# A conv and top-k attention layer: the order of index scores, conv taps, norm and pointwise product is rearranged

## What was changed

Fourteen taps of VectorE's chunk leave the stretch ahead of the attention and go into its ticks; that chunk is now 3, not 2. ScalarE makes 74 of its 93 taps, not 62, ahead of the attention, and the rest in ticks 0 to 18, not 8 to 38. Reciprocal and scaling come one tick earlier. The index scores are cut in groups with u and g products between them. The norm starts at tick 29, not 42, one chunk per tick, and its four variance products take one tick each. The pointwise product moves from behind the attention into ticks 48 to 51, and the first output products from ticks 34 and 38 to 43 and 45. The output products of a block are now made whole, block by block. The transposes for the next layer follow one block earlier.

```diff
@@ -2115,19 +2115,24 @@
 ATTEND = [(t, h0, g) for t, g in ((0, 4), (1, 2), (2, 1), (3, 1)) for h0 in range(0, 8, g)]
 TICKS = 2 * (len(ATTEND) - 1) + 11
 GC_AT = {1: 0, 5: 1, 10: 2, 24: 3}
-OUT_AT = {34: 0, 38: 1}
-
-PROD_AT, TAPS = 8, 14
-TAP_SETS = {1: (14, 18), 5: (18, 22), 10: (22, 26), 24: (26, 31)}
+OUT_AT = {43: 0, 45: 1}
+PW_AT = {48: 0, 49: 1, 50: 2, 51: 3}
+SILU_AT = {44: ("yc", (0, 1, 2)), 45: ("yc", (3,)), 46: ("gc", (0, 1)), 47: ("gc", (2,)), 48: ("gc", (3,))}
+
+TAP_SETS = {1: (0, 6), 5: (6, 12), 10: (12, 18), 13: (18, 19), 15: (19, 20), 17: (20, 21), 19: (21, 22), 21: (22, 23),
+            23: (23, 24), 24: (24, 30), 26: (30, 31)}
+PROD_AT, PRODS = 0, 74
 EARLY = (0, 1, 2, 3)
 HT_BANKS = ((6, 7), (0, 1), (2, 3), (0, 1))
 C_BANKS = ((6,), (7,), (2,), (3,))
 CT_BANKS = ((0,), (1,), (6,), (7,))
-U_BANKS = ((4,), (4,), (5,), (4,))
-G_BANKS = ((5,), (6,), (7,), (6,))
-LN_AT = {"mu": 42, "sub": 43, "var": 46, "rstd": 48, "scale": 49}
-
-POOLED, OWN = (0, 1, 3), 2
+U_BANKS = ((4,), (4,), (4,), (6,))
+G_BANKS = ((5,), (7,), (7,), (7,))
+IS_BANKS = (0, 1, 2, 3, 6)
+LN_AT = {"mu": 29, "rstd": 40}
+SUB_AT, VAR_AT, SCALE_AT = 30, 35, 41
+
+POOLED, OWN = (0, 1, 2), 3
 SUM_BANK = 5
 
 
...
@@ -2176,6 +2181,20 @@
     i = product(pe, b, [(k.YT2[:, 4 * half + c, t * 128:(t + 1) * 128], w[:, c, n * 512:(n + 1) * 512]) for c in range(4)],
                 bool(half), not half)
     i.then_inc(*(k.pe.step("o2 attention", l, t, n) if half else k.pe.step("o2", l, t, n)))
+
+
+def pe_out_full(k, pe, l, t, n, among):
+    B, R = k.banks, k.ring
+    b = B.take(pe, k.dve, "o2", l, t, n, among=among)
+    for half in (1, 0):
+        w = R.at((f"w2_out{l}", half), 4, 1024)
+        pe.wait_ge(*R.landed((f"w2_out{l}", half)))
+        i = product(pe, b, [(k.YT2[:, 4 * half + c, t * 128:(t + 1) * 128], w[:, c, n * 512:(n + 1) * 512]) for c in range(4)],
+                    bool(half), not half)
+        if half:
+            i.then_inc(*k.pe.step("o2 attention", l, t, n))
+        else:
+            i.then_inc(*k.pe.step("o2", l, t, n))
 
 
 def pe_attend(k, pe, l):
@@ -2225,18 +2244,19 @@
             product(pe, b, [(R.at(("gc", l), 8, 512)[:, c, f * 128:(f + 1) * 128], k.HT[:, c, :])
                             for c in range(8)]).then_inc(*P.step("gc2", l, f))
         if tick == LN_AT["mu"]:
-            b = B.take(pe, V, "mu", l, among=EARLY)
+            b = B.take(pe, V, "mu", l, among=(6, 7))
             pe.wait_ge(*V.done("tap", l, OWN, 30))
             pe.wait_ge(*k.pool.done("sum", l, POOLED[2], 30))
             product(pe, b, [(k.C("mean"), k.YC[:, f, :]) for f in range(4)]).then_inc(*P.step("mu", l))
-        if tick == LN_AT["var"]:
-            b = B.take(pe, V, "var", l, among=EARLY)
+        if VAR_AT <= tick < VAR_AT + 4:
+            t = tick - VAR_AT
+            b = B.at("var", l) if t else B.take(pe, V, "var", l, among=(6, 7))
             pe.wait_ge(*A.done("ysq", l, 3))
-            for t in range(4):
-                i = product(pe, b[:, t:t + 1], [(k.PADC[:, f, t * 128:(t + 1) * 128], k.C("mean", 0, 1)) for f in range(4)])
-            i.then_inc(*P.step("var", l))
+            i = product(pe, b[:, t:t + 1], [(k.PADC[:, f, t * 128:(t + 1) * 128], k.C("mean", 0, 1)) for f in range(4)])
+            if t == 3:
+                i.then_inc(*P.step("var", l))
         if tick == LN_AT["rstd"]:
-            b = B.take(pe, V, "rstd", l, among=EARLY)
+            b = B.take(pe, V, "rstd", l, among=(6, 7))
             pe.wait_ge(*k.pool.done("root", "var", l))
             for t in range(4):
                 i = product(pe, b[:, t * 128:(t + 1) * 128], [(k.var[:, t:t + 1].broadcast_to([128, 128]), k.ident)])
@@ -2244,6 +2264,13 @@
         if tick in OUT_AT:
             pe.wait_ge(*V.done("uv", l, 0, 1))
             pe_out_part(k, pe, l, 0, OUT_AT[tick], 1, (6, 7))
+        if tick in PW_AT:
+            f = PW_AT[tick]
+            pe.wait_ge(*R.landed(("w_pw2", l)))
+            b = B.take(pe, V, "pw", l, f, among=EARLY)
+            pe.wait_ge(*A.done("yc", l, 3))
+            product(pe, b, [(R.at(("w_pw2", l), 4, 512)[:, c, f * 128:(f + 1) * 128], k.YC[:, c, :])
+                            for c in range(4)]).then_inc(*P.step("pw", l, f))
 
 
 def pe_layer(k, pe, l):
...
@@ -2276,12 +2303,18 @@
         b = B.take(pe, A, "qi", l, f, among=EARLY)
         product(pe, b, [(w[:, c, f * 128:(f + 1) * 128], k.CQ[:, c, :]) for c in range(2)]).then_inc(*P.step("qi", l, f))
     pe.wait_ge(*V.done("cT", l, 3))
-    for t in (3, 2, 1):
-        pe_index_scores(k, pe, l, t)
+    pe_index_scores(k, pe, l, 3, range(8))
+    pe_index_scores(k, pe, l, 2, range(3))
+    pe_glu(k, pe, l, 1, "u")
+    pe_index_scores(k, pe, l, 2, range(3, 8))
+    pe_glu(k, pe, l, 1, "g")
+    pe_index_scores(k, pe, l, 1, range(5))
+    pe_glu(k, pe, l, 2, "u")
+    pe_index_scores(k, pe, l, 1, range(5, 8))
     B.lend(SUM_BANK, V, "is", l, 23)
-    for f in (1, 2, 3):
-        pe_glu(k, pe, l, f, "u")
-        pe_glu(k, pe, l, f, "g")
+    pe_glu(k, pe, l, 2, "g")
+    pe_glu(k, pe, l, 3, "u")
+    pe_glu(k, pe, l, 3, "g")
     pe.wait_ge(*R.landed(("ga", l)))
     for f in range(4):
         pe_by_feature(k, pe, ("ga2", l, f), A, R.at(("ga", l), 8, 512), f, k.HT, EARLY)
@@ -2291,25 +2324,15 @@
         b = B.take(pe, A, "qq", l, h, among=(4, 5, 6, 7))
         product(pe, b, [(w[:, c, h * 128:(h + 1) * 128], k.CQ[:, c, :]) for c in range(2)]).then_inc(*P.step("qq", l, h))
     pe_attend(k, pe, l)
-    for t in (1, 2):
+    pe.wait_ge(*V.done("pw", l, 3))
+    for n in range(2):
+        pe_out_part(k, pe, l, 0, n, 0, None)
+    for t in (1, 2, 3):
         pe.wait_ge(*V.done("uv", l, t, 1))
         for n in range(2):
-            pe_out_part(k, pe, l, t, n, 1, (2 * t - 2, 2 * t - 1))
-    w = R.at(("w_pw2", l), 4, 512)
-    pe.wait_ge(*R.landed(("w_pw2", l)))
-    pe.wait_ge(*A.done("yc", l, 3))
-    for f in range(4):
-        b = B.take(pe, V, "pw", l, f, among=(4, 5))
-        product(pe, b, [(w[:, c, f * 128:(f + 1) * 128], k.YC[:, c, :]) for c in range(4)]).then_inc(*P.step("pw", l, f))
-    pe.wait_ge(*V.done("uv", l, 3, 1))
-    for n in range(2):
-        pe_out_part(k, pe, l, 3, n, 1, (4, 5))
-    pe.wait_ge(*V.done("pw", l, 3))
-    for t in range(4):
-        for n in range(2):
-            pe_out_part(k, pe, l, t, n, 0, None)
-        if l == 0 and t > 1:
-            pe_ht(k, pe, 1, t - 2)
+            pe_out_full(k, pe, l, t, n, (2 * t - 2, 2 * t - 1))
+        if l == 0:
+            pe_ht(k, pe, 1, t - 1)
 
 
 def pe_row_sum(k, pe, t):
...
@@ -2454,31 +2480,41 @@
     for i, dst, gain in ((0, k.CQ[:, 0, :], k.P(f"qg{l}", 0, 1)), (2, k.KV, k.P(f"kvg{l}"))):
         act.wait_ge(*P.done("cT", l, i))
         act.e.activation(dst, B.at("cT", l, i), ACT.Identity, scale=gain, bias=0.0).then_inc(*A.step("cT", l, i))
+    taps = iter(range(93))
+
+    def tap(n):
+        for _ in range(n):
+            act_tap(k, act, l, next(taps))
+
+    def score(lo, hi):
+        for n in range(lo, hi):
+            act_index_score(k, act, l, n)
+            if n % 2:
+                tap(1)
+
     act_glu(k, act, l, 0)
     for f in range(4):
         act_copy(k, act, k.QI[:, f, :], B.at("qi", l, f), "qi", l, f)
-        act_tap(k, act, l, f)
-    for n in range(24):
-        act_index_score(k, act, l, n)
-        if n % 2:
-            act_tap(k, act, l, 4 + n // 2)
-    for i in range(16, 62):
-        act_tap(k, act, l, i)
-        if i in SIGMOID_AFTER:
-            act_glu(k, act, l, SIGMOID_AFTER[i])
-        if i in GATE_AFTER:
-            act_ga(k, act, l, GATE_AFTER[i])
-    act_ga(k, act, l, 3)
+        tap(1 + f % 2)
+    score(0, 16)
+    tap(2)
+    act_glu(k, act, l, 1)
+    score(16, 21)
+    tap(3)
+    score(21, 24)
+    tap(5)
+    act_glu(k, act, l, 2)
+    tap(14)
+    act_glu(k, act, l, 3)
+    for f in range(4):
+        tap(6)
+        act_ga(k, act, l, f)
     for h in range(8):
         act.wait_ge(*P.done("qq", l, h))
         act.e.activation(k.QQ[l][:, h, :], B.at("qq", l, h), ACT.Copy, scale=128 ** -0.5).then_inc(*A.step("qq", l, h))
+        tap(1)
+    assert next(taps) == PRODS
     act_attend(k, act, l)
-    for f in range(4):
-        act.wait_ge(*(V.done("ln", l, f) if f < 3 else V.done("rstd", l)))
-        act.e.activation(k.YC[:, f, :], k.YC[:, f, :], ACT.Silu, scale=k.P(f"lng{l}", f, f + 1),
-                         bias=k.P(f"lnb{l}", f, f + 1)).then_inc(*A.step("yc", l, f))
-    for f in range(4):
-        act.e.activation(k.GC[:, f, :], k.GC[:, f, :], ACT.Silu).then_inc(*A.step("gcs", l, f))
     for t in range(4):
         for n in range(2):
             act.wait_ge(*P.done("o2", l, t, n))
...
@@ -2588,20 +2622,19 @@
                 *V.step("tap", l, f, j))
 
 
-def dve_index_scores(k, dve, l, t):
+def dve_index_scores(k, dve, l, lo, hi):
     V = k.dve
-    nk = (t + 1) * 128
-    S = k.banks.views[SUM_BANK][:, 0:nk]
-    for h in range(8):
-        n = 8 * (3 - t) + h
```

(111 more changed lines are left out.)

## The computation

```python
h = rmsnorm(x, g_pre[l]) * (1 + scale) + shift
u_val, u_gate, g_conv, c_q, c_kv, k_idx, w_idx, g_attn = split(h @ w_in[l])
# conv branch, 512 channels
a = u_val * sigmoid(u_gate)
y = causal_depthwise_conv(a, conv_w, width=31) + conv_b
y_conv = (silu(layernorm(y)) @ w_pw2) * silu(g_conv)
# attention branch: an indexer picks 128 keys per query, 8 heads share one latent key/value
q, q_idx = rms(c_q) @ w_uq, rms(c_q) @ w_qidx            # 8 heads of 128, 8 heads of 64
score = sum_h w_idx[:, h] * relu(q_idx[:, h] @ k_idx.T)   # causal; the best 128 keys are kept
p = softmax(q @ kv.T / sqrt(128) + bias(distance))        # over the kept keys
y_attn = ((p @ kv) @ w_uv) * silu(g_attn)
y = concat(y_conv, y_attn) @ w_out
x = x + gate * rmsnorm(y, g_post[l])
```

## Where the time went without the edit

| | us |
|---|---|
| median of 3 runs | 1755.41 (1754.64 to 1760.36) |
| the profiled execution: time, span | 1756.53, 1755.0 |
| TensorE (PE) busy, share of the span | 1610.8, 92% |
| VectorE (DVE) busy | 721.9, 41% |
| ScalarE (ACT) busy | 477.8, 27% |
| GpSimd (POOL) busy | 362.4, 21% |
| granted TensorE clock, mean | 0.955 |

### One profiled run, no edit

How to read it: one execution, slowest core, us unless ns; L and a number is a source line. 1 busy time by engine, 2 the same in 40 slices (tenths; PEclk the granted TensorE clock), 3 DMA queues, 4 the chain that set the end, 5 groups by cost and what they waited for, 6 DMA issues and landing times.

```text
span 1755.0 us, 15347 instructions
## 1 busy us (share of the span) xinstructions
PE 1610.8 (92%) x5808; PEld 788.1 (45%) x5808; DVE 721.9 (41%) x1529; ACT 477.8 (27%) x980; POOL 362.4 (21%) x348
## 2 busy tenths in 40 slices
PE   7999999999999699988888788899989999999998
PEld 4434456644554333333333333444455454445553
DVE  3846535254252322110110110549774143987622
ACT  2022242101121110000000001566366134635621
POOL 4700000001000111110211110148143012832500
PEclk9999999999999799989898898999999999999999
DMA  9511032456264599999999998602102130020101
GB/s 333 192 48 49 0 120 96 147 203 237 72 238 199 218 405 403 405 403 407 408 402 399 408 415 353 226 1 72 72 1 91 53 109 1 15 106 24 49 1 48
DMA packets 72401, 325.98 MB, mean 186 GB/s; under 512 B 10458, under 2 KB 13682, under 8 KB 59904
## 3 DMA queue, kind: packets, MB, share of 16 engines
q1 hardware_dynamic: 64976, 310.23, 45.5%
q0 software_dynamic: 6144, 10.52, 1.8%
q10 hardware_dynamic: 1200, 4.17, 0.6%
HBM read 320.60 MB, written 12.68 MB: 190 GB/s over the span
## 4 chain that ended last, share of the span: by engine, by line
PE 70%; DMA 21%; DVE 5%; ACT 2%; issue 1%; POOL 0%; POOLq 0%; SPq 0%; DVEq 0%; ACTq 0%
PE bank L190 66%; DMA arena<-in_w 16%; DMA arena<-x_rows,arena 3%; PE bank L2200 1%; DVE arena L2660 1%; DMA x_rows<-arena 1%; ACT arena L2375 1%; DVE arena L2647 1%; DMA arena<-in_x 0%; DVE arena L2662 0%; PE bank L929 0%; PE bank L680 0%; PE bank L2147 0%; PE bank L592 0%; DMA y_rows<-arena 0%
## 5 line engine op out<-in xcount | busy, mean ns | idle before, releaser
L190 PE MATMUL bank<-arena 128*128 128x512 f32 (+10 forms) x4944 | 1509.1, 547 | 85.7 <-DMA arena<-in_w 51.5
L190 PEld LDWEIGHTS bank<-arena 128*128 128x128 f32 (+5 forms) x4944 | 685.5, 176 | 842.3 <-issue 785.0
L2822 POOL TENSOR_TENSOR arena<-arena 128x512 f32<-128x512 f32 x180 | 198.8, 1104 | 205.7 <-ACT arena L2428 188.3
L1834 DVE SCALAR_TENSOR_TENSOR arena<-arena,bank 64x512 f32<-64x512 f32 x32 | 24.0, 750 | 317.4 <-ACT arena L1247 317.4
L1891 POOL TENSOR_TENSOR arena<-arena 128x1 f32<-128x1 f32 (+2 forms) x44 | 34.1, 775 | 566.5 <-DVE arena L1282 342.0
L2428 ACT ACTIVATE arena<-arena 128x512 f32<-128x512 f32 x180 | 126.7, 724 | 19.0 <-POOL arena L2822 18.9
L1013 ACT COPY arena<-bank 128x512 f32<-128x512 f32 (+3 forms) x115 | 61.1, 538 | 233.4 <-PE bank L190 130.7
L1247 ACT ACTIVATE arena<-bank,arena 64x512 f32<-64x512 f32 x32 | 21.9, 683 | 363.8 <-PE bank L190 363.8
L1912 POOL DMA_INDIRECT y_rows<-arena x32 | 32.3, 1011 | 409.0 <-ACT arena L1258 222.2
L1294 DVE SCALAR_TENSOR_TENSOR arena<-arena 128x512 f32<-128x512 f32 x84 | 78.4, 933 | 2.7
L1827 DVE TENSOR_TENSOR arena<-bank,arena 128x512 f32<-128x512 f32 x32 | 22.1, 692 | 105.8 <-PE bank L929 105.7
(11 more groups left out here) (268 smaller groups left out, 895.8 us busy)
## 6 DMA issues: line engine op xcount, KB each, us to landing
arena<-in_w SPq DMA_DIRECT2D x96, 2048.0 KB, 40.6
arena<-in_w_in SPq DMA_DIRECT2D x15, 2048.0 KB, 9.2
arena<-in_w_ada SPq DMA_DIRECT2D x12, 2048.0 KB, 8.6
arena<-in_w_out SPq DMA_DIRECT2D x6, 2048.0 KB, 7.9
arena<-in_w_xk SPq DMA_DIRECT2D x2, 2048.0 KB, 9.8
arena<-in_w_xv SPq DMA_DIRECT2D x2, 2048.0 KB, 11.0
arena<-in_w_xq SPq DMA_DIRECT2D x2, 2048.0 KB, 10.0
arena<-in_w_xo SPq DMA_DIRECT2D x2, 2048.0 KB, 9.1
```

The source lines that it names most:

```text
L190: i = pe.e.matmul(o, l, r, start=first and j == 0, stop=last and j == len(pairs) - 1)
L2822: pool.e.tensor_tensor(yc, yc, k.prod[l][n % 4], ALU.add).then_inc(*k.pool.step("sum", l, f, j))
```

## On the chip

New time over old: 0.994, so faster.

The changed kernel took 1745.78 us, median of 8 runs (1740.28 to 1746.89), beside 1755.03 us for the kernel before (1752.79 to 1760.36). The ratio is 0.994 with an interval of 0.9929 to 0.9952: 0.6% faster, 9.3 us by the medians and some 10.5 us by the ratio. The profiled execution took 1742.52 us, its span is 1741.0 us.

A forecast was written before the change was run, and what follows sets the result against it. The prediction took TensorE to set the time in both layers, so only its idle time could be won: 8 us at the index scores plus 10 us in the attention, 18 us, to 1737 us, range 1725 to 1751 us.

The forecast's parts named there:

- The attention: TensorE's transposes wait 18.4 us for VectorE's scaling; one tick earlier removes over half; 5 us per layer net, 10 in all.
- The index scores: TensorE idles among 24 heads paced by ScalarE; u and g products between groups win 4 us per layer, 8 in all.
- The taps: Middle attention ticks: VectorE carries one more tap in seven ticks, losing no time only where it had slack; no separate size.
- Norm, pointwise and output products: Last attention ticks: pointwise product fills gaps of one group's chain; middle ticks lose output products as filler; no separate size.
- The other side: In the ticks, taps and bunched work delay TensorE about 1 us in 28 steps; near 1765 us; slower: chance 0.07.

## Review

### Why the prediction was right in time and wrong in its sum

**The time.** Forecast were 1737 us, 1725 to 1751 us, and faster; measured were 1745.78 us beside 1755.03, a ratio of 0.994 (0.9929 to 0.9952). The main cause is the reciprocal and scaling of the probabilities one tick earlier: made alone in the kernel before, it took the time to 1742.72 us beside 1754.38, a ratio of 0.9931 (0.9912 to 0.9949). That is as much as the whole change; all the rest of it nets nothing beside it. The changed kernel with the scaling put back to its old tick was not run, so it is shown that this edit alone is enough for the win, and not that the rest could win nothing without it. The forecast gain of 18 us was nearly twice the measured one; the range held it.

**The attention, forecast as 10 us in all.** The forecast said that TensorE's transposes wait 18.4 us for the scaling and that one tick earlier should remove more than half of that. As a step this was right and too cautious: with that edit alone the waits for the scaling fell to 2.4 us, and in the second layer the stretch from the first transposes to tick 24 fell from 32.6 to 28.8 us, the rest from 124.9 to 121.7 us. VectorE had its work in the wrong order: mask and maximum of a newer group, which TensorE did not need yet, stood ahead of the scaling that it stood waiting for. As a term of the sum, net of what the taps cost, the 10 us failed: in the changed kernel the early ticks became 5.0 us longer over both layers and all behind tick 24 became 5.5 us shorter, so 0.5 us is left of 10. The reason is with the taps below.

**The index scores, forecast as 8 us in all.** This step failed as a term that could be added. The idle time among the scores was there, and the groups took it away: up to the attention the changed kernel is 4.0 and 5.9 us shorter in the two layers, more than forecast. About half of that is TensorE's clock, which the forecast had named, and not idle time: in the 10 us behind the scores the kernel before was granted 0.83 of the clock in the first layer and 0.66 in the second, which took some 1.7 and 3.4 us, and the changed kernel was granted the whole clock. But the forecast added the term to the attention as if they were independent. With the groups VectorE ends the best keys (the last line of their search is L2623 before, L2656 after) 110 us after the layer's transposes, not 101 us, while TensorE is at the attention 4 to 6 us earlier. The slack of VectorE, 5.7 us idle ahead of its first addition in the attention (L2638), was the price. Before, with fourteen taps between the two lines:

```profile
1564.70 0.30 DVE L2623 TENSOR_SCALAR arena<-arena 128x256 f32<-128x256 f32 x1
...
1581.36 0.70 DVE L2638 TENSOR_TENSOR bank<-bank,arena 128x512 f32<-128x512 f32 x1 [5.67 <-PE bank L190]
```

and after, without taps between them:

```profile
1565.63 0.29 DVE L2656 TENSOR_SCALAR arena<-arena 128x256 f32<-128x256 f32 x1
1567.46 0.70 DVE L2671 TENSOR_TENSOR bank<-bank,arena 128x512 f32<-128x512 f32 x1 [1.53 <-PE bank L190]
```

With the groups alone in the kernel before, the taps still ahead of the attention, the time was 1759.94 us beside 1753.28, a ratio of 1.0036 (1.0023 to 1.0049): slower.

**The taps, forecast to cost time only where VectorE had no slack.** It had none: VectorE was busy 13.00 of 13.00 us between ticks 13 and 23 of the changed kernel, and behind six taps of 6.78 us the scaling came so late that TensorE stopped for 3.3 us in each layer. The clock paid too: over the 17.5 us behind that stop TensorE was granted 0.90 of its clock, some 1.7 us, and in the early ticks of the kernel before 1.00. Of the 2.6 us that these ticks became longer in the second layer, this is the larger part; idle time grew only from 4.4 to 5.3 us. Leaving thirteen taps per layer out of the changed kernel won some 10 us (1732.33 us beside 1753.28, a ratio of 0.9882, 0.9862 to 0.9902, for 0.994). But putting fourteen taps back ahead of the attention lost the whole win (1753.17 us beside 1753.28, a ratio of 0.9993, 0.9979 to 1.0007), since there they make VectorE late for the first groups: TensorE waits 10.4 us for two scalings. The groups need the moved taps, and the moved taps eat what the groups win. Of the changed kernel, with the scores put back in one piece the ratio was 0.9985 (0.9971 to 1.0), with the taps put back 0.9993, with both put back 0.9942 (0.9929 to 0.9955; 1744.91 us beside 1754.38), with neither 0.994. Each of the two looks worth 8 or 9 us when it alone is undone; the pair is worth nothing.

**Norm, pointwise and output products, forecast as filler for the last ticks.** With these, ScalarE's taps and the earlier scaling the ratio was 0.9942; with the earlier scaling alone 0.9931. The intervals overlap, so the moved fillers won nothing that can be measured. Behind tick 24 the second layer took 120.4 us with them and 121.7 us without, and the early ticks 32.4 and 28.8 us. They also brought waits that the kernel before did not have: in both layers of the changed kernel TensorE waits 2.4 us for the squares of the norm, 2.2 us for its scaling and 2.2 us for the gate behind the pointwise product.

**The other side, forecast as 1765 us if VectorE is held up in the ticks.** Its mechanism, TensorE waiting in the ticks for a VectorE held up by taps, is what happened, at a smaller price: the early ticks became 2.4 and 2.6 us longer in place of shorter. The forecast had it as an alternative to the gain; it was a part of the sum.

**What stays open.** Whether the rest of the change taken together, groups with moved taps, ScalarE's taps and fillers, would win something without the earlier scaling was not run. Open is also why the changed kernel with the scores in one piece was about as fast in the second layer of its profiled execution (285.0 us) as the changed kernel (285.1 us), while its ratio lies some 8 us above: its runs scatter over 8 us, and only one of them has a trace. That one is 5.4 us longer than the changed kernel's in the first layer alone (318.7 for 313.3 us), where the granted clock was 0.66 in the 10 us behind the scores; how the other runs lost their time was not seen.

### What to carry to other kernels

Before an idle engine is filled, look at which engine is next: here TensorE came 4 to 6 us earlier to a stage ahead of which VectorE had 5.7 us of slack, VectorE was done with its search 9 us later, and the slack was gone. In a software pipeline on engines that work in order, first look at the order within a tick: the result that another engine stands waiting for goes ahead of the work that nobody needs yet. Moving reciprocal and scaling by one tick won by itself as much as a change of many parts, and only runs of the parts alone, and of a pair, could show it; a table of stages by the trace showed the win ahead of the attention, where that edit does nothing.

### What the runs showed of the hardware

VectorE's taps are slower while GpSimd adds. Thirteen taps took 10.21 us in the kernel before with the score groups alone, 0.79 us each, and GpSimd did nothing in that time. In the changed kernel with scores and taps put back, which has more of ScalarE's products ahead of the attention for GpSimd to add, they took 18.16 us, 1.40 us each, and GpSimd was busy for 10.07 us of it. Busy time in the two stretches (VectorE the third, GpSimd the fifth figure behind the length):

```profile
1579.87:1590.08 10.21, 10.21 (x39) 5.88 (x38) 9.78 (x14) 1.88 (x2) 0.00 (x0) 1.00 0.31 103
```

```profile
1560.26:1578.42 18.16, 18.16 (x49) 8.52 (x48) 17.73 (x14) 12.11 (x19) 10.07 (x9) 1.00 0.50 171
```

VectorE's timeline of the second kernel:

```profile
1560.26 18.16 DVE L2611 SCALAR_TENSOR_TENSOR arena<-arena 128x512 f32<-128x512 f32 x13
```

and GpSimd's in the same stretch, one add after the other:

```profile
1566.67 1.09 POOL L2843 TENSOR_TENSOR arena<-arena 128x512 f32<-128x512 f32 x1 [0.63 <-ACT arena L2453]
1568.39 1.09 POOL L2843 TENSOR_TENSOR arena<-arena 128x512 f32<-128x512 f32 x1 [0.63 <-ACT arena L2453]
1570.11 1.09 POOL L2843 TENSOR_TENSOR arena<-arena 128x512 f32<-128x512 f32 x1 [0.63 <-ACT arena L2453]
```

The moved taps and ScalarE's earlier products thus cost VectorE more than the count of taps says: six taps took 6.78 us in the changed kernel, where 0.79 us each would give 4.7 us. GpSimd was busy for 4.28 us of these 6.78 us, and no DMA ran, so DMA traffic is not the reason there. The Trainium skill, "GPSIMD Engine Reference", section "1. Specifications", says that GpSimd's interfaces to SBUF, the on-chip memory, are shared with VectorE and that they contend with VectorE's instructions that have two SBUF inputs; a tap is one, and the rows above agree with it.

The order of the scores also touched TensorE's clock. Busy time by stretch of the kernel before, right behind the scores of its second layer, with the granted clock third from the end:

```profile
1493.60:1500.00 6.40, 6.40 (x10) 2.92 (x11) 5.42 (x12) 6.40 (x15) 5.68 (x6) 0.50 0.01 3
```

and of the changed kernel from its scores to the attention:

```profile
1477.00:1583.00 106.00, 105.91 (x275) 48.33 (x276) 89.64 (x194) 70.33 (x130) 76.92 (x71) 1.00 0.17 60
```

Behind 13.6 us of scores, of which TensorE was busy 12.1 us, 6.4 us ran at the lower level of 1.2 GHz, which is 3.2 us lost within this window; in the changed kernel the whole stretch was granted 2.4 GHz. It did not happen each time: the 252 matmuls behind the scores took 102.66 and 104.15 us in the two layers before, and 101.00 us in the first layer with the earlier scaling alone, where the full clock was granted. Of the eight traced layers with the scores in one piece, five were granted a lower clock in the 10 us behind the scores (0.83 once, 0.66 four times) and three the full one. With the scores in groups all eight were granted the full clock, and a stretch of 278 matmuls took 106.7 or 106.8 us in each.
